# Native fp32 output projection on two column groups, and layer norms laid out as (half, token) x 512

**Profiler page.** One profiled execution on the slowest core, in us unless ns is written; L12 is line 12 of the kernel. 1 busy time (PEld: TensorE's weight loads), 2 busy tenths in 40 slices (PEclk: granted clock), 3 DMA queues, 4 the chain that ended last, 5 costly groups with the idle time before them and its releaser, 6 DMA issues.

```text
span 354.9 us, 3577 instructions; the slowest of 8 cores (343.7 to 354.9 us)
## 1 busy us (share of the span) xinstructions
PE 290.4 (82%) x1217; PEld 172.3 (49%) x1217; DVE 232.1 (65%) x568; ACT 106.8 (30%) x217; POOL 74.4 (21%) x73
## 2 busy tenths in 40 slices
PE   8999999799994999669778968789868497666662
PEld 7887998578994859622215432155312122111110
DVE  2668798797425554959969559744586846555455
ACT  4667784663627011233001210004100021000011
POOL 1000000000000000703342522355242155334000
PEclk9999999989998799957899998899998789999998
DMA  6994799944699992799999999999999999999971
GB/s 192 330 310 130 241 276 308 302 164 118 199 282 320 323 314 45 224 307 343 344 345 339 346 347 343 339 331 311 343 332 349 339 347 346 343 339 335 317 262 30
DMA packets 15346, 101.67 MB, mean 286 GB/s; under 512 B 1884, under 2 KB 2268, under 8 KB 4832
## 3 DMA queue, kind: packets, MB, share of 16 engines
q0 software_dynamic: 9360, 67.11, 55.4%
q1 hardware_dynamic: 5968, 34.34, 31.7%
HBM read 101.18 MB, written 0.26 MB: 286 GB/s over the span
## 4 chain that ended last, share of the span: by engine, by line
PE 41%; DMA 36%; DVE 11%; issue 5%; ACT 3%; another core or an unknown queue 2%; POOL 1%; SPq 0%; DVEq 0%; POOLq 0%; ACTq 0%
DMA tile<-in_experts,eidx 29%; PE proj L396 14%; PE small L690 11%; DMA wo_m<-in_w_out 5%; PE proj L636 3%; PE small L418 2%; PE small L436 2%; DMA raw_even<-in_w_in 2%; ACT wo_m_hi L851 1%; PE small L684 1%; PE small L538 1%; PE small L600 1%; DVE xd L1245 1%; POOL tile L1295 1%
## 5 line engine op out<-in xcount | busy, mean ns | idle before, releaser
L690 PE MATMUL small<-tile,adiag 128*64 128x512 f32 x256 | 129.0, 651 | 42.1 <-DVE adiag L1253 42.1
L1295 POOL DMA_INDIRECT tile<-in_experts,eidx x63 | 69.7, 1106 | 232.7 <-DVE eidx L1178 121.4
L1245 DVE CUSTOM_DVE_ANT_0 xd<-tile,h 128x1024 f32<-128x1024 f32 x64 | 78.3, 1224 | 38.8 <-DMA tile<-in_experts,eidx 36.0
L690 PEld LDWEIGHTS small<-tile,adiag 128*64 128x64 f32 x256 | 34.6, 147 | 134.4 <-DVE adiag L1253 75.0
L902 ACT ACTIVATE gel<-dots 128x1 f32<-128x1 f32 x64 | 12.7, 203 | 126.1 <-DVE dots L1245 125.8
L1253 DVE TENSOR_SCALAR adiag<-cst,gel,gate 128x64 f32<-128x64 f32 x64 | 22.8, 357 | 26.1 <-ACT gel L902 25.8
L396 PE MATMUL proj<-x_hi,hi_even 128*128 128x512 f32 (+1 forms) x64 | 23.4, 366 | 0.0
L396 PE MATMUL proj<-x_hi,lo_even 128*128 128x512 f32 (+1 forms) x64 | 23.2, 362 | 0.0
L396 PE MATMUL proj<-x_lo,hi_even 128*128 128x512 f32 (+1 forms) x64 | 23.1, 362 | 0.0
L947 DVE TENSOR_TENSOR lo_odd<-raw_odd,hi_odd 128x1024 fp32r<-128x1024 f32 x12 | 14.0, 1216 | 2.8 <-ACT hi_odd L730 2.8
L947 DVE TENSOR_TENSOR lo_even<-raw_even,hi_even 128x1024 fp32r<-128x1024 f32 x8 | 9.4, 1222 | 6.4 <-ACT hi_even L730 6.4
(11 more groups left out here) (234 smaller groups left out, 459.9 us busy)
## 6 DMA issues: line engine op xcount, KB each, us to landing
raw_odd<-in_w_in SPq DMA_DIRECT2D x4, 1024.0 KB, 11.9
raw_even<-in_w_in SPq DMA_DIRECT2D x4, 1024.0 KB, 7.3
raw_odd<-in_x_rows SPq DMA_DIRECT2D x2, 1024.0 KB, 9.1
wo_a<-in_w_out SPq DMA_DIRECT2D x1, 2048.0 KB, 16.1
w_vm<-in_w_in SPq DMA_DIRECT2D x1, 2048.0 KB, 10.9
wo_m<-in_w_out SPq DMA_DIRECT2D x1, 2048.0 KB, 17.1
wq_first<-in_w_query SPq DMA_DIRECT2D x2, 1024.0 KB, 9.4
wq_b<-in_w_query SPq DMA_DIRECT2D x1, 2048.0 KB, 17.9
```

Source lines behind the costliest of these rows:

```text
L690: ins = mm(acc_banks[i][0:T, :], adiag[n % DIAGS][:], tile[n % SLOTS][:, 1, i * 512:(i + 1) * 512], start=False, stop=n == TILES - 1)
L1245: v.tensor_tensor_reduce(out=xd[:], in0=tile[n % SLOTS][:, 0, :], in1=h1[:], scale=1.0, scalar=0.0, op0=ALU.mult, op1=ALU.add, accum_out=d ...
L1295: nc.gpsimd.indirect_dma_start(tile[n % SLOTS][:].rearrange("p a d -> p (a d)"), None, experts, bass.IndirectOffsetOnAxis(eidx[:, n // TOP ...
```

**Starting point.**

| What | Value |
|---|---|
| Time, median of 3 runs | 357.25 us (356.9 to 360.73) |
| The profiled execution: its own time | 356.76 us |
| Its span on the slowest core | 354.9 us (the 8 cores: 343.7 to 354.9) |
| Busy: PE, DVE, ACT, POOL | 82%, 65%, 30%, 21% |
| DMA moved | 101.67 MB, of them 67.11 MB by the expert gathers |
| DMA in the stretch 85 to 90 us | 0 GB/s |
| Granted TensorE clock, 110 to 115 and 115 to 120 us | 0.78 and 0.54 of full speed |

**Reference program.**

```python
def _token_mixing(h, w_in, ..., w_out):
    proj = h @ w_in
    q_a, k_a, v_a, x_m, v_m, o_m, gates = jnp.split(proj, SPLIT_POINTS, axis=-1)
    attn = _dilated_attention(q_a, k_a, v_a)
    mlstm = _mlstm_mixer(x_m, v_m, o_m, gates, conv_w, conv_b, w_mq, w_mk, ...)
    return jnp.concatenate([attn, mlstm], axis=-1) @ w_out

def _peer(h, w_query, sub_keys, w_down, w_up):
    qry = (xt @ w_query).reshape(T, PEER_HEADS, 2, PEER_KEY_DIM // 2)
    sc = jnp.einsum('thpc,hpkc->thpk', qry, sub_keys)
    v1, i1 = lax.top_k(sc[:, :, 0], PEER_TOPK)
    v2, i2 = lax.top_k(sc[:, :, 1], PEER_TOPK)
    ...
    best, pos = lax.top_k(cand, PEER_TOPK)
    gate = jax.nn.softmax(best, axis=-1)
    ...
        a = jnp.einsum('tkd,td->tk', w_down[ib], xb)
        a = jax.nn.gelu(a, approximate=False) * gb
        return jnp.einsum('tk,tkd->td', a, w_up[ib])

def reference(x, ...):
    mix = _token_mixing(h, ...)
    h = _layer_norm(DEEPNORM_ALPHA * h + mix, ln1_g, ln1_b)
    ffn = _peer(h, ...)
    h = _layer_norm(DEEPNORM_ALPHA * h + ffn, ln2_g, ln2_b)
```

**Modification.** The output projection multiplies unsplit fp32 rows of the tokens (64 wide) by unsplit fp32 weights; the two column halves of `w_out` go to the two partition halves of one bank, that is to two column groups of TensorE. The residual enters that bank by a matmul with `alpha_ident`. The layer norm works on 128 x 512 values (half, token), and the halves' statistics are averaged by a small matmul. `h1` for the dots is spread afterwards. The expert sum also goes to two column groups of one bank. The square root's table is loaded earlier. `w_vm` is fetched after `st_done` into the place of `kT` and `xc`; the query weights go into other places, and the first of them is fetched right behind `wo_m`.

```diff
+            load_norm(ln1_sb, ln1, ln1_in)
+            sp.wait_ge(st_done, 1)
+            sp.dma_start(w_vm[:], w_in[VM_COLUMNS]).then_inc(w_vm_in, 16)
             sp.wait_ge(va_done, KC)
-            sp.dma_start(w_vm[:], w_in[VM_COLUMNS]).then_inc(w_vm_in, 16)
             sp.dma_start(wo_m[:], w_out[:, HALF_K:KD, :]).then_inc(wo_m_in, 16)
+            sp.dma_start(wq_first[:], w_query[0]).then_inc(wq_in[0], 16)
             sp.wait_ge(z_done, len(z_banks))
...
             sp.dma_start(wq_b[:], w_query[1]).then_inc(wq_in[1], 16)
+            sp.dma_start(wq_c[:], w_query[2]).then_inc(wq_in[2], 16)
             sp.wait_ge(num_done, 1)
-            sp.dma_start(wq_c[:], w_query[2]).then_inc(wq_in[2], 16)
             sp.dma_start(wq_d[:], w_query[3]).then_inc(wq_in[3], 16)
...
             for p in range(PAIRS):
                 for c in range(KC):
-                    ins = mm(turned_banks[p][:, 0:P], va[:, c, p * P:(p + 1) * P], pT[p][:, c, :],
-                             start=c == 0, stop=c == KC - 1)
-                ins.then_inc(ot_done, 1)
+                    for j in range(2):
+                        half = slice(j * AE, (j + 1) * AE)
+                        ins = mm(attended_banks[p // 2][half, p % 2 * T:(p % 2 + 1) * T], va[:, c, p * P + j * AE:p * P + (j + 1) * AE],
+                                 pT[p][:, c, j * T:(j + 1) * T], start=c == 0, stop=c == KC - 1)
+            def project(k, w_rows):
+                for i in range(2):
+                    ins = mm(out_bank[i * T:(i + 1) * T, :], cat[:, k, :], w_rows[:, i * W:(i + 1) * W],
+                             start=False, stop=k == KD - 1)
+                return ins
+            pe.wait_ge(xd_in, 16)
+            mm(out_bank[:], alpha_ident, xr[:], start=True, stop=False)
+            pe.wait_ge(wo_a_in, 16)
             for k in range(HALF_K):
                 if k == 2:
                     turn_outputs()
-                pe.wait_ge(cata_lo_ready, k + 1)
-                pe.wait_ge(wo_a_lo_ready, k + 1)
-                for part in (wo_a_hi, wo_a_lo):
-                    for i in range(2):
-                        mm(out_banks[i][:], cat_hl[:, k, :], part[:, k, i * 512:(i + 1) * 512], ...)
+                if k % 2 == 0:
+                    pe.wait_ge(cata_ready, k // 2 + 1)
+                project(k, wo_a[:, k, :])
+            pe.wait_ge(catm_ready, 1)
+            pe.wait_ge(wo_m_in, 16)
+            for k in range(HALF_K):
+                ins = project(HALF_K + k, wo_m[:, k, :])
+            ins.then_inc(out_done, 1)
-            for i in range(2):
-                pe.wait_ge(sum_copied, i + 1)
-                mm(fold_banks[i][:], fold2, xd[:, i * 512:(i + 1) * 512], start=True, stop=True).then_inc(fold_done, 1)
...
+            def mean_halves(nth):
+                pe.wait_ge(stat_ready, nth)
+                mm(stat_bank[:, 0:2], mean2, lmv[:], start=True, stop=True).then_inc(stat_done, 1)
+            def spread_h1():
+                for i in range(2):
+                    half = slice(i * T, (i + 1) * T)
+                    mm(spread_banks[i][:], fold2[half, :], hs[half, :], start=True, stop=True).then_inc(spread_done, 1)
...
             def up(n):
...
+                    mm(acc_bank[:], alpha_ident, hs[:], start=True, stop=False)
                 for i in range(2):
-                    ins = mm(acc_banks[i][0:T, :], adiag[n % DIAGS][:],
-                             tile[n % SLOTS][:, 1, i * 512:(i + 1) * 512], ...)
+                    ins = mm(acc_bank[i * T:(i + 1) * T, :], adiag[n % DIAGS][:],
+                             tile[n % SLOTS][:, 1, i * W:(i + 1) * W], start=False, stop=n == TILES - 1)
...
             run(og[:], og[:], ACT.Tanh, scale=0.5).then_inc(o_tanh, 1)
+            run(lsd[:, 0:1], one, ACT.Sqrt)
...
-            for k in range(HALF_K):
-                high_rows(wo_a_hi, wo_a, k, wo_a_hi_ready)
-            act.wait_ge(wo_m_in, 16)
-            for k in range(HALF_K):
-                high_rows(wo_m_hi, wo_m, k, wo_m_hi_ready)
...
-            low_rows(wo_m_lo, wo_m, wo_m_hi, 0, wo_m_hi_ready, wo_m_lo_ready)
-            low_rows(wo_m_lo, wo_m, wo_m_hi, 1, wo_m_hi_ready, wo_m_lo_ready)
...
+            def layer_norm(nth, dst, params, bank, done, ready):
+                dve.wait_ge(done, 1)
+                dep(v.bn_stats(lstats[:, 0, :], bank[:]))
+                v.bn_aggr(lmv[:], lstats[:, 0:1, :]).then_inc(stat_ready, 1)
+                dve.wait_ge(stat_ready, nth)
+                dve.wait_ge(stat_done, nth)
+                dep(v.tensor_copy(lmean[:], stat_bank[:, 0:2]))
+                dep(v.tensor_tensor(ldev[:], lmv[:, 0:1], lmean[:, 0:1], ALU.subtract))
+                v.scalar_tensor_tensor(lvar[:], ldev[:], ldev[:], lmean[:, 1:2], ALU.mult,
+                                       ALU.add).then_inc(var_ready, 1)
                 for i in range(2):
+                    cs = slice(i * 2 * P, (i + 1) * 2 * P)
...
```

More of the change, by code:

```diff
@@ L59 @@
 C_IDENT, C_ALPHA, C_FOLD, C_IOTA = 0, P, 2 * P, 3 * P
-C_EPS, C_ONE, C_COLS = C_IOTA + TOPK, C_IOTA + TOPK + 1, C_IOTA + TOPK + 2
+C_EPS, C_ONE, C_MEAN = C_IOTA + TOPK, C_IOTA + TOPK + 1, C_IOTA + TOPK + 2
+C_COLS = C_MEAN + P
 CHUNKS = ((0, 1), (1, 2), (2, 4), (4, 6), (6, 8))
@@ L111, in build @@
         eps, one = cst[:, C_EPS:C_EPS + 1], cst[:, C_ONE:C_ONE + 1]
-        ln1_sb, = overlaid(("ln1_sb", [P, 2, D], F32))
+        mean2 = cst[:, C_MEAN:C_MEAN + P]
+        ln1_sb, = overlaid(("ln1_sb", [P, 2, W], F32))
         mask_sb = sb(ctx, "mask_sb", [P, 2, S])
@@ L120, in build @@
         xd = sb(ctx, "xd", [P, D])
+        xr = sb(ctx, "xr", [P, W])
         conv_sb = sb(ctx, "conv_sb", [P, MH, TAPS + 1])
@@ L145, in build @@
         lmv = sb(ctx, "lmv", [P, 2])
+        lmean = sb(ctx, "lmean", [P, 2])
+        ldev = sb(ctx, "ldev", [P, 1])
+        lvar = sb(ctx, "lvar", [P, 1])
         lsd = sb(ctx, "lsd", [P, 2])
@@ L158, in halves_of @@
             return [blocks[:, i * HALF_K:(i + 1) * HALF_K, :] for i in range(2)]
-        x_raw, x_lo, wo_a_hi = overlaid(("x_raw", [P, KD, S], F32), ("x_lo", [P, KD, S], F32R),
-                                        ("wo_a_hi", [P, HALF_K, D], F32R))
+        x_raw, x_lo, zT = overlaid(("x_raw", [P, KD, S], F32), ("x_lo", [P, KD, S], F32R),
+                                   ("zT", [P, KD, MH * T], F32))
         tile = [sb(ctx, f"tile{i}", [P, 2, D]) for i in (0, 1)]
-        raw_even, lo_even, wo_m, wo_m_lo = overlaid(
-            ("raw_even", [P, NC_, D], F32), ("lo_even", [P, NC_, D], F32R),
-            ("wo_m", [P, HALF_K, D], F32), ("wo_m_lo", [P, HALF_K, D], F32R))
+        raw_even, lo_even, wo_m = overlaid(("raw_even", [P, NC_, D], F32), ("lo_even", [P, NC_, D], F32R),
+                                           ("wo_m", [P, HALF_K, D], F32))
         tile += [sb(ctx, f"tile{i}", [P, 2, D]) for i in (2, 3)]
         raw_odd, lo_odd = overlaid(("raw_odd", [P, NC_, D], F32), ("lo_odd", [P, NC_, D], F32R))
+        wq_b = sb(ctx, "wq_b", [P, KD, W])
+        x_hi, = overlaid(("x_hi", [P, KD, S], F32R))
         wq_first = sb(ctx, "wq_first", [P, KD, W])
-        x_hi, w_vm = overlaid(("x_hi", [P, KD, S], F32R), ("w_vm", [P, KD, W], F32))
-        wq_d = sb(ctx, "wq_d", [P, KD, W])
-        hi_even, wo_m_hi = overlaid(("hi_even", [P, NC_, D], F32R), ("wo_m_hi", [P, HALF_K, D], F32R))
+        hi_even, = overlaid(("hi_even", [P, NC_, D], F32R))
         tile += [sb(ctx, f"tile{i}", [P, 2, D]) for i in (4, 5)]
@@ L181, in build @@
         xt_hi, xt_lo = hi_odd, lo_odd
-        wq_b = sb(ctx, "wq_b", [P, KD, W])
+        wq_c = sb(ctx, "wq_c", [P, KD, W])
         conv_scope = ExitStack()
@@ L194, in build @@
         key_scope.close()
-        zT, = overlaid(("zT", [P, KD, MH * T], F32))
-        wq_c = sb(ctx, "wq_c", [P, KD, W])
+        w_vm, = overlaid(("w_vm", [P, KD, W], F32))
+        wq_d = sb(ctx, "wq_d", [P, KD, W])
         row_scope = ExitStack()
@@ L207, in build @@
         p_hi = sb(mix_scope, "p_hi", [P, NC_, MH * T], F32R)
-        sb(mix_scope, "below_cat", [P, 640])
-        cat_hl = sb(mix_scope, "cat_hl", [P, KD, 2 * T], F32R)
+        sb(mix_scope, "below_cat", [P, 1152])
+        cat = sb(mix_scope, "cat", [P, KD, T])
         p_lo, = overlaid(("p_lo", [P, NC_, MH * T], F32R))
@@ L215, in build @@
         mix_scope.close()
-        ln2_sb = sb(ctx, "ln2_sb", [T, 2, D])
-        h1T = sb(ctx, "h1T", [P, KD, P])
-        qryT = sb(ctx, "qryT", [P, 2, 2, P])
+        ln2_sb = sb(ctx, "ln2_sb", [P, 2, W])
+        hs = sb(ctx, "hs", [P, W])
+        h1T = sb(ctx, "h1T", [P, KD, T])
+        qryT = sb(ctx, "qryT", [P, 2, 2, T])
         sc = [sb(ctx, f"sc{i}", [P, 2, NK]) for i in range(2)]
@@ L265, in build @@
             "mvar_ready", "msd_ready", "o_done", "o_low_copied", "o_ready", "o_tanh", "om_ready"))
[L266 to L272, removed]
+        catm_done, catm_ready = sem("catm_done"), sem("catm_ready")
```

(151 more changed lines are left out.)

38 lines of the change are left out of this document (13 added, 25 removed).

**After the run.** The kernel now needs 2.4% less time.

The changed kernel took 349.86 us (median of 4 runs, 349.14 to 350.11) beside 358.02 us for the kernel before on the same chips: a ratio of 0.9759, 95% interval 0.9727 to 0.9791. A ratio here compares the means of the executions and leaves out the few of either kernel in which a die ran slower, so it can differ a little from the quotient of the medians. The profiled execution took 349.14 us and its slowest core spanned 347.2 us; the cores now lie between 344.3 and 347.2 us, where they lay between 343.7 and 354.9.

What follows compares the result with a forecast made beforehand. The prediction took the DMA to bound the kernel behind the first gather: 357.25 us less 10 for the earlier first gather and 1.5 for the tail gives about 345.8 us, range 341.5 to 351.5.

Steps and rivals of the forecast that it cites:

- Bound by the DMA behind the first gather: From the first expert gather to the end: 67.11 MB at about 340 GB/s set the end time.
- First gather 10 us earlier: Chain to the first expert gather: first `eidx` ready at about 131 us instead of 140.9, 10 us earlier.
- Two column groups overlap: Output projection: 32 records of 512 columns run two at a time and take about 7 us.
- The earlier fetch of the value weights brings `wo_m`, the second half of the projection's weights, in time: Weight fetches: `w_vm` fills the empty DMA stretch ahead of 90 us, so `wo_m` and first query weights arrive in time.
- The norm on 512 columns saves 1 us: Layer norm behind the projection: 512 instead of 1024 columns saves about 1 us after paying for the averaging matmul.
- The gathers keep their time: Expert gather stage: it keeps its 200 us, with no change.
- The tail goes from 3.7 to about 2 us: Expert sum's last 8 records: from 3.7 to about 2 us, unless the clock falls; 1.5 us in the sum.
- these loads set the pace: Query matmuls ahead of the gathers: their time stays, as their weight loads set their pace.

**Why the prediction was right in its sum's main term and short in the others.**

The main cause: the output projection no longer waits for its late weights to be split, so the chain from the mixing product (the mLSTM's weights times the token rows) to the first expert gather is shorter, and the first gather of the slowest core is issued at 130.55 us instead of 141.16. Behind it the gathers are bound by the DMA, and what the first gather gains or loses arrives at the end almost one for one: with every first gather held back by 7.2 us, the changed kernel took 356.6 us instead of 349.9. The order of the fetches and the expert sum were each tried apart and are not the cause. The unsplit product, the earlier load of the square root's table (1.28 us of the old chain) and the new norm were not tried one by one, so how the gain divides among them is read from the chains only.

- **Bound by the DMA behind the first gather: right.** 67.11 MB came at 322 to 344 GB/s in every fortieth of the span from 148 to 330 us. Neither the order of the weight fetches (350.1 us with the old one), nor one column group instead of two for the expert sum (349.9 us), nor a clock of 0.97 instead of 0.63 late in the run (349.0 us) moved the time by as much as 1 us.
- **First gather 10 us earlier: right, 10.6 measured.** Before, the second half of the weights landed at 108.2 us on the slowest core. ScalarE split it for 3.9 us ahead of the norm's square root and of the copies, the mLSTM's normed output (`om`) came at 114.6, TensorE sat idle from 110.3 to 115.0 and did the first nine records of the projection at 0.43 us each where 0.23 is full speed, and the matmul that folds the two row halves ended at 126.8. After the change the product is summed at 116.3 with no idle time ahead of it. From the end of the mixing product to the first gather it was 37.5 us and is 27.9. That the forecast of 131 us was met so closely is in part luck: TensorE was done with the mLSTM's value product at 106.3 us and not at 107.4 as before, the sum was done at 116.3 and not at 118, and the norm gave none of the 1 us expected of it.
- **Two column groups overlap: right.** The projection's 32 records took 1.87 + 5.30 us, 0.22 each; the same 512-column record took 0.46 us alone in the tail before. The Trainium skill says so in "TensorEngine Tiling (Array Packing)", Key Properties: different tiles of the array can execute matmuls in parallel. The trace agrees: two such records, one on each group, took about the time of one alone.
- **The earlier fetch of the value weights brings `wo_m`, the second half of the projection's weights, in time: true, but beside the unsplit product it did not matter.** With the old fetches in the new kernel `wo_m` landed at 105.5 us and was used at 112.5, mixing product to first gather was 27.9 us again, and the time was 350.1 us. With the new fetch alone in the old kernel the four splits (3.78 us) and the table load (1.28 us) stood in the chain: on a core at full clock it was 31.4 us, where 37.5 is without and 27.9 with the whole change. The time was still 357.9 us (ratio 0.9964, interval 0.9924 to 1.0003), with two cores at a lower clock in 8 of 10 executions; on the four cores of the other die the slowest span was 352.0 us, and 355.4 without the new fetch. The two remedies overlap, since both take the same landing off the chain; the unsplit product also takes away what follows it.
- **The norm on 512 columns saves 1 us: wrong in sign, and small.** From the sum's end to the first half of the normalized tokens it was 2.6 us and is now 3.2. The shorter passes (0.39 and 0.50 us instead of 0.75 and 0.76) save less than the averaging matmul and three small VectorE operations cost. The steps from there to the gather gave the 0.6 us back: from the sum's end to the first gather it was 14.3 us and is 14.2.
- **The gathers keep their time: the term that was missed most.** From the first gather's issue to the last dot it was 204.4 us on the slowest core of the profiled execution before and 207.5 after, which the forecast put at no difference; this is its largest miss, some 3 us. A second profile of the unchanged kernel showed 206.7 on its slowest core, so part of it is that a single profile was taken as the stage's time. The mean over the cores was 203.5 and 205.5 us in these two profiles of the unchanged kernel and 206.5 after the change, so 1 to 3 us are longer for a cause that stays open. That the cores now gather in step would fit and isn't shown.
- **The tail goes from 3.7 to about 2 us "unless the clock falls": it fell.** The tail is the expert sum's last 8 records, behind the last gathers. They took 3.72 us at a granted clock of 0.50, the lower of its two levels (1.2 GHz). With both halves of the sum on one column group TensorE was busy for 102 instead of 91 us of the stretch from 200 to 345 us, the clock was 1.00 in the tail, and they took 3.67 us. With idle matmuls added behind each tile from the 30th on the clock was 1.00 there too and the 8 records took 1.08 and 1.03 us, with 1.06 us of the added work between them. So the doubled throughput was paid back in clock. The Trainium skill, "TensorE: Matmul & The Clock Gate", Part 1, states the rule: the default state is the throttled one, and activity releases it. The runs agree: over 200 to 345 us the granted clock was 0.63 with two groups alone, 0.96 with one group, and 0.88 with the idle matmuls added, which begin in that stretch.

The sum: forecast 345.8 us, measured 349.86. Of the 4 us between them, 3.1 are the gather stage, about 1.3 the tail, 0.8 that the kernel before measured 358.02 and not 357.25 us; the first gather gave 0.6 more than forecast. These make 4.6 us. The 0.5 us too much is that the pieces are read from two single executions, whose spans lie 7.7 us apart, where the medians lie 8.2 us apart.

**What to carry to other kernels.**

Splitting weights for a faster pass costs a stage on ScalarE and VectorE behind the landing; where that landing is late, an unsplit product on two column groups can take the same TensorE time and start at once (here 32 records of 0.22 to 0.23 us at full clock either way). Two remedies for one wait don't add, so try each alone before both are credited. Halving an engine's work where it isn't the bound may only lower its clock: compare the durations of single records, not the busy share. And a stage of 200 us differed by 2 us between two executions of one kernel, so two profiles are worth more than a careful reading of one.

**What the runs showed of the hardware that was not expected.**

- While other cores were not yet gathering, the early ones moved 367 and 366 GB/s (cores 4 and 6 before, 140 to 150 us); with all eight gathering in that stretch after the change they moved 298 and 300 GB/s.
- Halving the columns hardly shortened the query matmuls: with 64 columns to multiply instead of 128 the 24 records behind the first 8 took 2.63 us, and 2.80 before. Both load the same 128 x 128 weights for every matmul, so the forecast that these loads set the pace fits, though no run changed the loads.
